# Delta rule keys: head norm by products with a block matrix of ones and full-width roots; the convolution's first tap in items 2 to 7

### Which function is being tuned?

```python
def gated_deltanet(pc, conv_w, a_log, dt_bias, o_norm):      # once per layer, DEPTH = 2, SEQ = 512
    q, k, v, z, b_in, a_in = split_cols(pc, GDN_SPLITS)      # 4 heads of 64
    qkv = silu(causal_dwconv(concatenate([q, k, v], -1), conv_w))   # 4 taps, 768 channels
    q, k, v = split(qkv, 3, axis=-1)
    q = l2_normalize(heads(q), 1e-6) * (GDN_HEAD ** -0.5)
    k = l2_normalize(heads(k), 1e-6)                         # k / sqrt(sum of squares in the head + 1e-6)
    beta = sigmoid(b_in)
    g = -exp(a_log) * softplus(a_in + dt_bias)
    o = chunk_gated_delta_rule(q, k, heads(v), g, beta)      # uses k and k * beta
    return rms_norm(o, o_norm) * silu(heads(z))
```

### What was edited?

The keys' squares are multiplied by the 128x128 matrix that has ones where row and column belong to the same head, so that each channel gets its head's sum. ScalarE takes the root of the full 128x512 of each chunk, and VectorE its reciprocal at that size. The column sums, the spread copy and the transposes of the keys are left out; those of the queries stay, and their sums come after the products. `outputs`, which scales the attention's last block, moves behind the keys' scaling. Tap one of the convolution moves from items 16 to 18 to items 2 to 7, one chunk in each; the other nine steps stay in items 16 to 26, with every fourth item free.

```diff
 (ScalarE, recurrences)
-                head_roots(2, 2, 1.0, EPS_NORM, 2)
+                for c in range(2):
+                    act.wait_ge(S["head_sum"], due("head_sum"))
+                    nc.scalar.activation(mem[:, U_NORMED + 2 + c, :], ps[:, 5 + c, :], ACT.Sqrt, scale=1.0, bias=eps(EPS_NORM)).then_inc(S["head_std"], 1)
                 factors_out()
                 head_roots(3, 2, 1.0, EPS_NORM)
...
 (VectorE, meanwhile)
-                    if 16 <= i < 28:
-
-                        tap, pair = (i - 16) // 3, (i - 16) % 3
+                    if 2 <= i < 8:
+                        ins = V.tensor_scalar(conv[:, i - 2, :], cv[:, i - 2, 0:T], param(f"conv{l}", i - 2), None, ALU.mult)
+                        if i == 7:
+                            link(ins)
+                    if 16 <= i < 28 and i % 4 < 3:
+
+                        tap, pair = (i - 12) // 4, i % 4
                         for c in range(2 * pair, 2 * pair + 2):
                             w = param(f"conv{l}", 6 * tap + c)
-                            if tap == 0:
-                                ins = V.tensor_scalar(conv[:, c, :], cv[:, c, 0:T], w, None, ALU.mult)
-                            else:
-                                ins = V.scalar_tensor_tensor(conv[:, c, :], cv[:, c, tap:tap + T], w, conv[:, c, :], ALU.mult, ALU.add)
-                        if i == 27:
+                            ins = V.scalar_tensor_tensor(conv[:, c, :], cv[:, c, tap:tap + T], w, conv[:, c, :], ALU.mult, ALU.add)
+                        if i == 26:
                             ins.then_inc(S["conv_ready"], 1)
...
 (VectorE, recurrences)
                 fresh_rows()
+                beta = core_mem[:, R_SQ:R_SQ + 2, :]
+                dve.wait_ge(S["beta_spread"], 64 * (l + 1))
                 dve.wait_ge(S["pv_done"], TB * 8 * (l + 1))
                 take_grams(l, 0, (0,))
-                head_inverse(mem[:, U_NORMED + 2:U_NORMED + 4, :], 2, 2)
-                outputs(TB * 8 * (l + 1))
-                beta = core_mem[:, R_SQ:R_SQ + 2, :]
-                dve.wait_ge(S["beta_spread"], 64 * (l + 1))
                 for c in range(2):
-                    dve.wait_ge(S["head_spread"], due("head_spread"))
-                    link(V.tensor_tensor(k[:, c, :], k[:, c, :], ps[:, 5 + c, :], ALU.mult))
+                    dve.wait_ge(S["head_std"], due("head_std"))
+                    root = mem[:, U_NORMED + 2 + c, :]
+                    link(V.reciprocal(root, root))
+                    link(V.tensor_tensor(k[:, c, :], k[:, c, :], root, ALU.mult))
                     ins = V.tensor_tensor(mem[:, 39 + c, :], k[:, c, :], beta[:, c, :], ALU.mult)
                 ins.then_inc(S["spread_taken"], 1)
+                outputs(TB * 8 * (l + 1))
                 mask_decays(2)
...
 (TensorE, recurrences)
-                for at, bank in ((2, 2), (0, 3)):
-                    pe.wait_ge(S["head_sq"], due("head_sq"))
-                    head_sums(mem_units(U_NORMED + at, U_NORMED + at + 1), bank, at).then_inc(S["head_sum"], 1)
+                pe.wait_ge(S["head_sq"], due("head_sq"))
                 pe.wait_ge(S["y_att_out"], TB * l + TB - 1)
-                pe.wait_ge(S["head_inv"], due("head_inv"))
                 for c in range(2):
-                    head_spread(mem[:, U_NORMED + 2 + c, :], 5 + c).then_inc(S["head_spread"], 1)
+                    nc.tensor.matmul(ps[:, 5 + c, :], const("ones_head"), mem[:, U_NORMED + 2 + c, :], start=True, stop=True).then_inc(S["head_sum"], 1)
+                pe.wait_ge(S["head_sq"], due("head_sq"))
+                head_sums(mem_units(U_NORMED, U_NORMED + 1), 3).then_inc(S["head_sum"], 1)
                 pe.wait_ge(S["spread_taken"], 3 * l + 2)
                 lower_grams(l, 0, (1,))
```

### What did one profiled run look like?

The page is one execution under the profiler, slowest core; times in us unless marked ns, Lnnn a source line. Parts: engine busy times, 40 slices in busy tenths (PEclk is TensorE's granted clock), DMA queues, the critical chain, the costliest instruction groups (busy, mean ns, idle before and its releaser), DMA issues.

```text
span 3438.1 us, 47354 instructions
## 1 busy us (share of the span) xinstructions
PE 3338.5 (97%) x16964; PEld 2746.6 (80%) x16964; DVE 1396.1 (41%) x2709; ACT 1261.8 (37%) x1984; POOL 1666.2 (48%) x2046
## 2 busy tenths in 40 slices
PE   8999999899999999999979999999999999999999
PEld 7888776788888888887768888878767888878887
DVE  5431598855221422138886522214563110241100
ACT  4222436534222422234563422223533332343321
POOL 6765543005665566655400366654304555445554
PEclk9999999799999999999989999999999999999999
DMA  5443321103443344323210244332202222222222
GB/s 188 146 147 110 106 91 62 38 20 130 145 146 112 127 144 143 122 96 107 74 50 2 92 147 145 131 110 80 74 1 80 98 98 94 85 83 94 98 98 98
DMA packets 114417, 344.73 MB, mean 100 GB/s; under 512 B 13368, under 2 KB 28376, under 8 KB 114160
## 3 DMA queue, kind: packets, MB, share of 16 engines
q1 hardware_dynamic: 98016, 287.30, 25.2%
q10 hardware_dynamic: 16272, 55.65, 4.8%
HBM read 334.99 MB, written 6.85 MB: 99 GB/s over the span
## 4 chain that ended last, share of the span: by engine, by line
issue 38%; POOL 33%; PE 27%; DVE 1%; POOLq 0%; ACT 0%; DVEq 0%; ACTq 0%
POOL w_lo L794 33%; PE ps L2458 7%; PE ps L2460 7%; PE ps L2459 7%; PE ps L3247 1%; PE ps L3226 1%; PE ps L2481 1%; PE ps L2482 0%; PE ps L3235 0%; PE ps L2486 0%; DVE stat L2345 0%; DVE sq L2338 0%; PE ps L3227 0%; POOLq L791 0%; PE ps L3332 0%
## 5 line engine op out<-in xcount | busy, mean ns | idle before, releaser
L794 POOL TENSOR_TENSOR w_lo<-w_raw,w_hi 128x256 fp32r<-128x256 f32 x2032 | 1660.1, 848 | 1740.9 <-ACT w_hi L844 1734.5
L2458 PE MATMUL ps<-h_hi,w_hi 128*128 128x512 f32 x2608 | 1020.6, 391 | 0.9 <-ACT mem L1061 0.9
L2460 PE MATMUL ps<-h_hi,w_lo 128*128 128x512 f32 x2608 | 1016.2, 390 | 0.0
L2459 PE MATMUL ps<-h_lo,w_hi 128*128 128x512 f32 x2608 | 1016.1, 390 | 0.0
L844 ACT ACTIVATE w_hi<-w_raw 128x1024 fp32r<-128x1024 f32 x508 | 536.6, 1058 | 913.6 <-DMA w_raw<-in_tiles 897.0
L2458 PEld LDWEIGHTS ps<-h_hi,w_hi 128*128 128x128 f32 x2608 | 490.0, 188 | 112.9 <-issue 6.1
L2460 PEld LDWEIGHTS ps<-h_hi,w_lo 128*128 128x128 f32 x2608 | 490.0, 188 | 102.6
L2459 PEld LDWEIGHTS ps<-h_lo,w_hi 128*128 128x128 f32 x2608 | 490.1, 188 | 100.8
L2459 PE MATMUL ps<-a_lo,w_hi 128*128 (+1 forms) x1120 | 436.7, 390 | 0.0
L2458 PE MATMUL ps<-a_hi,w_hi 128*128 (+1 forms) x1056 | 411.1, 389 | 0.0
L2460 PE MATMUL ps<-a_hi,w_lo 128*128 (+1 forms) x1056 | 411.0, 389 | 0.0
(11 more groups left out here) (500 smaller groups left out, 3509.3 us busy)
## 6 DMA issues: line engine op xcount, KB each, us to landing
w_raw<-in_tiles SPq DMA_DIRECT2D x500, 512.0 KB, 3.3
ada_raw<-in_ada_tiles ACTq DMA_DIRECT2D x96, 512.0 KB, 3.3
mem<-mem SPq DMA_DIRECT2D x80, 64.0 KB, 2.0
w_raw<-turned_tiles SPq DMA_DIRECT2D x8, 512.0 KB, 3.4
x<-in_x_t SPq DMA_DIRECT2D x2, 1024.0 KB, 6.9
sq<-in_cond ACTq DMA_DIRECT2D x4, 512.0 KB, 3.9
mem<-gates SPq DMA_DIRECT2D x8, 256.0 KB, 4.1
turned_tiles<-in_tiles SPq DMA_DIRECT2D x4, 512.0 KB
```

What stands on the lines that cost most here:

```text
L794: ins = nc.gpsimd.tensor_tensor(w_lo[:, s, part], w_raw[:, s, part], w_hi[:, s, part].bitcast(F32), ALU.subtract)
L2458: nc.tensor.matmul(bank, wh, hi, start=first, stop=False, skip_group_check=True)
L2459: nc.tensor.matmul(bank, wh, lo, start=False, stop=False, skip_group_check=True)
L2460: return nc.tensor.matmul(bank, wl, hi, start=False, stop=last, skip_group_check=True)
```

### What were the times without the change?

| what | value |
|---|---|
| time, median of 3 | 3441.35 us |
| profiled execution: own time, span | 3439.89 us, 3438.1 us |
| busy share PE, PEld, DVE, ACT, POOL | 97%, 80%, 41%, 37%, 48% |
| granted TensorE clock, mean of the span | 0.984 |
| PE busy in 600 to 650 us (layer 0), granted clock | 38.16 of 50 us, 0.74 |
| PE busy in 1750 to 1800 us (layer 1), granted clock | 38.17 of 50 us, 0.77 |
| DVE busy in the same stretches | 40.59 and 41.98 us |
| ACT activation, 128x512 from PSUM (L986) | 598 ns each |
| DVE scaling of an attention block, 128x512 (L1940) | 688 ns each |

### What did the forecast say?

It took the key-norm chain that TensorE waits for, once per layer, as the bound: +8.8 us, less 2 us from the moved tap, nearly 7 us, plus perhaps a little for the clock, giving 3448.8 us (range 3444 to 3453.5).

### What happened to the run time?

The edit hardly moved the run time (+0.21%).

The changed kernel takes 3446.67 us (median of 20 runs, 3441.99 to 3457.13) where the kernel before takes 3440.47 us (median of 20 runs). The ratio is 1.0021, with a 95% interval of 1.0015 to 1.0027: 7.2 us slower, between 5.2 and 9.3 us. (The two medians differ by 6.2 us and the two means by 8.0 us; the ratio lies between them, and the text goes by it.) The traced execution of the changed kernel, of 3441.99 us, is its fastest of 20, while that of the kernel before, of 3439.89 us, lies near its median.

The account below looks back on a forecast made before the run.

Parts of the forecast that it names:

- one chain through all engines: Between last attention item and first corner products, once per layer: TensorE waits, so a microsecond there is one of the total.
- two reciprocals of 128x512 per layer: VectorE, key norm: about 3.45 us each; with two multiplications of 0.69 us, about 4.75 us per chunk, 9.5 us for both.
- The chain from the end of the last attention product to VectorE's mask of the decays: Key norm after the change: 1.9 + 9.5 + 0.7, about 12.1 us, against 8.4 us (layer 0) and 7.0 us (layer 1).
- predicted +8.8: Longer key-norm chain in both layers: 3.7 us more in layer 0 and 5.1 us more in layer 1.
- The moved tap: Tap one leaves items where VectorE sets the pace: 0.5 to 1.5 us back per layer, 2 us together.
- The clock: Behind the chain: longer idling of TensorE, at a lower granted clock, may add a little; no size given.
- The sum's net: Both layers: 8.8 us of longer chain less 2 us from the moved tap; nearly 7 us stay.
- its chances: Whole kernel: faster by over 0.2%, 0.06; within 0.2%, 0.41; slower by over 0.2%, 0.53.

### Why was the prediction right?

- **The wait is TensorE's, and so the kernel's.** The prediction said that between the attention's last item and the delta rule's corner products one chain through all engines sets the end, and that each microsecond there counts. With one idle reciprocal of 3.35 us per layer added to the old kernel, the time rose by 0.15% (interval 0.05 to 0.25%), 5.2 us for 6.7 us of added work, of which its trace has 6.2 us in that stretch. That holds.
- **The main cause: two reciprocals of 128x512 per layer on VectorE.** They were put at 3.45 us each, from a single row of 1744 ns at 256 columns; they measured 3.34 us. The chain from the end of the last attention product to VectorE's mask of the decays was put at 12.1 us, and it is 11.97 us in the trace (609.51 to 621.48). In its terms, 1.9 us for product and root was added up from 1.2 and 0.6 and measured 1.94, and 9.5 us for the reciprocals and multiplications measured 9.4. The stretch from the last attention products to the step in which VectorE takes the first products of the scaled keys (the corner step) grows from 10.55 to 14.13 us in layer 0 and from 9.19 to 14.13 us in layer 1: +8.5 us, predicted +8.8. With the reciprocals left out (keys multiplied by a scaled root, all else of the change in place), the stretch is 7.35 us and the kernel takes 3434.18 us instead of 3446.67. The rest of the new norm is cheaper than the old one; only the reciprocal, done on 512 columns where the old form did it on 16, turns the gain around.
- **Why the reciprocal is so dear.** From 256 to 512 columns it grows by 1.6 us, 6.3 ns per column; a multiplication grows by 0.53 us from 512 to 1024 columns (0.69 to 1.22 us), 1.04 ns per column. The Trainium skill, "VectorE: DVE Perf Modes", section "First, the fixed hardware budget", says that the reciprocal is an iterative divide with a repeat count of 8. The trace's factor of six per column points the same way; that the repeats are the reason, no run here shows.
- **The moved tap gives back little.** Moving the convolution's first tap was to give back 2 us in both layers together. The traces show the attention 2.0 us shorter in layer 0 (56.3 to 54.3) and 1.4 us in layer 1 (63.2 to 61.8), 3.4 us; with the tap moved alone the ratio was 0.9993 (0.9984 to 1.0002). By these traces the term was set too low by some 1.4 us; the time of the tap moved alone, 2.4 us under before (5.5 under to 0.7 over), does not tell 2 from 3.4.
- **The clock was a remark with no number of its own.** The prediction allowed that longer idling of TensorE, at a lower granted clock behind it, may add a little; the forecast has 0.65 us for it, which is what it lies above 3441.35 + 8.8 - 2. The longer stretch and the shorter attention of the traces make 8.5 - 3.4 = 5.1 us, the measured difference is 7.2 us (5.2 to 9.3). The reason that the prediction hinted at is not borne out. The granted clock is nearly that of before (0.76 against 0.74 at 600 to 650 us, 0.86 against 0.89 at 650 to 700), and with TensorE at work on spare products during the wait it rose to 0.86 in the first stretch, while the kernel took 3452.62 us.
- **What stays open.** With the norm changed alone the kernel was 15 us slower (ratio 1.0044), over 6 us more than its stretch to the corner step explains. One slower execution of that kernel, 7 us over its fastest, shows where such a surplus can lie: a stretch of low clock (0.57) came at 665 to 685 us, where the recurrences wait for TensorE, instead of at 650 to 665 us, and cost 5.5 us in one layer. Why it falls later is not known. Executions over 10 us above the old kernel's median are 6 of 20 of the changed kernel and 4 of 5 with the norm alone. A reciprocal added to the old chain as a plain delay brought 1 of 11 only, filling the wait did not remove them (5 of 6), and without the reciprocals the same products on TensorE did not bring them. That a late stretch of low clock also makes up the changed kernel's last 2 us was not shown.
- **What was luck.** The sum's net of 6.8 us against 5.1 us in the traces was too high, since the chain was put 0.3 us too long and the gain 1.4 us too low; a loss of some 2 us that the prediction had no cause for came on top. So the predicted 3448.8 us, near the measured 3446.67, partly owes its closeness to a net too high and a loss left out, which cancel. Of its chances the runs decide little: the measured 0.15 to 0.27% lies on both sides of the 0.2% that parts them.

### What carries over to other kernels?

Before a norm is moved from a narrow form (one column per head) to full width to save transposes, price the reciprocal at the new width from a row of the profile: here 512 columns cost 3.34 us where 16 cost 0.25 us. Two of them, 6.7 us a layer, are more than the 3.2 and 1.8 us by which the chain was shorter than the old one without them. Count the whole duration of a reciprocal on the chain that the other engines wait for. To take the product but keep the reciprocal on a narrow form was not tried; the kernel without any reciprocal, at 3434.18 us, bounds what it could bring at some 6 us under the kernel before. Where VectorE sets the pace in some items and idles in others, moving a few steps between them can pay, but only by what the paced items really give back: by the traces the attention was 3.4 us shorter here for 5.8 us of moved work (twelve steps of 0.48 us).

### What did the runs show that was not expected?

A stretch at TensorE's lower level is cheap or dear by where it falls. In two executions of the kernel with the norm changed alone, the stretches of low clock lay 15 us apart (650 to 665 and 665 to 685 us); eight products of 128x64 of the recurrences' second block took 1.10 us at full clock and 1.97 us in the low stretch, while in the block ahead VectorE set the pace and the same level cost little: by 666.6 us the two executions were level again. The lines of the fastest and of the slower execution:

```profile
667.75 1.10 PE L2926 MATMUL ps<-core_mem 128*128 128x64 f32 x8
```

```profile
667.88 1.97 PE L2926 MATMUL ps<-core_mem 128*128 128x64 f32 x8
```

In the slower execution TensorE had waited 2.04 and 2.35 us, at 660 and at 664 us, just ahead of the fall. Twelve microseconds lay between the executions of that kernel (3445.64 to 3457.76 us), so a single trace, which for this kernel, for the changed one and for the one with spare products was of the fastest execution, can hide as much as the change itself is worth.
